# Seams of an mLSTM kernel in another order, gate products beside other products, x prepared by quarter

**Trace summary.** The page is one execution under the profiler, slowest core; times in us unless marked ns, Lnnn a source line. Parts: engine busy times, 40 slices in busy tenths (PEclk is TensorE's granted clock), DMA queues, the critical chain, the costliest instruction groups (busy, mean ns, idle before and its releaser), DMA issues.

```text
span 1691.1 us, 29469 instructions
## 1 busy us (share of the span) xinstructions
PE 1661.6 (98%) x11873; PEld 1593.3 (94%) x11873; DVE 1079.6 (64%) x2080; ACT 804.6 (48%) x1339; POOL 298.0 (18%) x574
## 2 busy tenths in 40 slices
PE   7999999999998999999999999999999999999998
PEld 6999999999997999999999989999999998999998
DVE  5856655655557868768687698566436636563755
ACT  4545344544554534435344445455444554545443
POOL 1102220122132322223222212021112000000000
PEclk9999999999999999999999999999999999999999
DMA  6546554655485766666666545366567654554533
GB/s 184 171 138 217 167 179 142 200 180 179 140 274 170 216 226 180 227 188 210 231 188 224 189 159 183 113 210 203 159 212 261 196 160 153 171 181 156 161 110 109
DMA packets 244232, 309.26 MB, mean 183 GB/s; under 512 B 14008, under 2 KB 219600, under 8 KB 244096
## 3 DMA queue, kind: packets, MB, share of 16 engines
q1 hardware_dynamic: 214352, 215.32, 41.7%
q0 software_dynamic: 29200, 91.23, 15.8%
q10 hardware_dynamic: 544, 0.82, 0.2%
HBM read 260.53 MB, written 46.79 MB: 182 GB/s over the span
## 4 chain that ended last, share of the span: by engine, by line
PE 89%; DVE 5%; ACT 3%; issue 1%; DMA 1%; SPq 0%; ACTq 0%; DVEq 0%
PE acc L177 24%; PE acc L178 24%; PE acc L179 24%; PE aux L1437 3%; PE aux L1288 2%; PE aux L1410 2%; DVE w_lo L157 1%; PE aux L1293 1%; ACT w_hi L152 1%; DMA raw<-in_a_w_in 1%; PE aux L1267 1%; PE aux L2679 1%; PE aux L1444 1%; PE aux L1456 1%; PE aux L2086 1%
## 5 line engine op out<-in xcount | busy, mean ns | idle before, releaser
L157 DVE TENSOR_TENSOR w_lo<-raw,w_hi 128x1024 fp32r<-128x1024 f32 x400 | 485.7, 1221 | 379.3 <-ACT w_hi L152 377.8
L177 PE MATMUL acc<-xg_hi,w_hi 128*128 128x304 f32 x1536 | 473.7, 308 | 2.3 <-issue 1.7
L179 PE MATMUL acc<-xg_hi,w_lo 128*128 128x304 f32 x1536 | 465.1, 303 | 0.0
L152 ACT ACTIVATE w_hi<-raw 128x1024 fp32r<-128x1024 f32 x400 | 414.0, 1055 | 106.7 <-PE acc L179 80.3
L178 PE MATMUL acc<-xg_lo,w_hi 128*128 128x304 f32 x1536 | 464.3, 302 | 0.0
L177 PEld LDWEIGHTS acc<-xg_hi,w_hi 128*128 128x128 f32 x1536 | 290.6, 189 | 4.6 <-issue 1.8
L178 PEld LDWEIGHTS acc<-xg_lo,w_hi 128*128 128x128 f32 x1536 | 291.6, 190 | 0.9
L179 PEld LDWEIGHTS acc<-xg_hi,w_lo 128*128 128x128 f32 x1536 | 291.0, 189 | 0.0
L104 POOL TENSOR_TENSOR cell<-cell 1x1 f32<-1x1 f32 x159 | 73.3, 461 | 1119.7 <-DVE xc_lo L868 322.6
L177 PE MATMUL acc<-xb_hi,w_hi 128*128 128x288 f32 x512 | 156.3, 305 | 0.9 <-DVE w_lo L157 0.9
L177 PE MATMUL acc<-hz_hi,w_hi 128*128 128x304 f32 x512 | 156.1, 305 | 0.4 <-DVE zs L929 0.4
(11 more groups left out here) (499 smaller groups left out, 3005.8 us busy)
## 6 DMA issues: line engine op xcount, KB each, us to landing
raw<-in_a_w_in SPq DMA_DIRECT2D x128, 512.0 KB, 3.9
raw<-in_a_w_out SPq DMA_DIRECT2D x64, 512.0 KB, 4.4
raw<-in_w_kvf SPq DMA_DIRECT2D x64, 512.0 KB, 4.6
raw<-in_b_w_in SPq DMA_DIRECT2D x64, 512.0 KB, 4.6
raw<-in_b_w_out SPq DMA_DIRECT2D x32, 512.0 KB, 3.5
raw<-in_a_wq SPq DMA_DIRECT2D x16, 512.0 KB, 3.8
raw<-in_a_wk SPq DMA_DIRECT2D x16, 512.0 KB, 3.6
raw<-in_a_wv SPq DMA_DIRECT2D x16, 512.0 KB, 4.9
```

Of the source, the lines that this page charges most:

```text
L152: act.activation(w_hi[:, s, :, :], raw[:, s, :, :], ACT.Copy).then_inc(hi_made, 1)
L157: dve.tensor_tensor(w_lo[:, s, :, :], raw[:, s, :, :], w_hi[:, s, :, :].bitcast(F32), ALU.subtract).then_inc(lo_made, 1)
L177: pe.matmul(acc[b][:, 0:width], wh, x_hi[:, k0 + k, :], start=st, stop=False)
L179: mm = pe.matmul(acc[b][:, 0:width], wl, x_hi[:, k0 + k, :], start=False, stop=last and k == 3)
```

**Old kernel.**

| what | before |
|---|---|
| median of the timed runs | 1692.38 us |
| profiled execution | 1692.91 us |
| its span | 1691.1 us |
| TensorE matmul busy | 1661.6 us (98%) |
| VectorE busy | 1079.6 us (64%) |
| ScalarE busy | 804.6 us (48%) |
| GpSimd busy | 298.0 us (18%) |
| mean DMA rate | 183 GB/s |
| granted TensorE clock, mean | 0.995 |

**Reference program.**

```python
xm, z = jnp.split(rmsnorm(x, norm_g) @ w_in, 2, axis=-1)
xc, new_buf = causal_conv(xm, conv_buf, conv_w, conv_b)
xc = jax.nn.silu(xc)
q = jnp.einsum('blhd,hde->blhe', xc_h, wq)
k = jnp.einsum('blhd,hde->blhe', xc_h, wk) * (A_HEAD_DIM ** -0.5)
v = jnp.einsum('blhd,hde->blhe', xm_h, wv)
gates = (g_in @ w_gate + b_gate).astype(jnp.float32)   # g_in: q, k, v of all heads side by side
ig, lf = gates[..., :A_HEADS], jax.nn.log_sigmoid(gates[..., A_HEADS:])
# per block and head: d and a from cumulative sums and running maxima of the gates
s = jnp.einsum('bhtd,bhsd->bhts', q, k) * d
num = jnp.einsum('bhts,bhse->bhte', s, v) + a[..., None] * jnp.einsum('bhtd,bhde->bhte', q, C)
den = jnp.sum(s, axis=-1) + a * jnp.einsum('bhtd,bhd->bht', q, n)
h = num / jnp.maximum(jnp.abs(den), jnp.exp(-m_t))[..., None]
C_new = decay[..., None, None] * C + jnp.einsum('bhs,bhsd,bhse->bhde', w, k, v)
h = head_layernorm(h, out_g) + skip * xc
x = x + (h * jax.nn.silu(z)) @ w_out
```

**Modification.** Four places change. At the start, the short rows of x (meta tokens, the end of the prompt, the sample) load as a first quarter, a second quarter and a half, the second quarter no longer behind the landing of the first; chunk 1 is asked for ahead of the second quarter of x; GpSimd asks for the parameters after five blocks are transposed, and for gate weights after all; blocks of x are turned as 2, 3, 3, 2, 2 beside the first five chunks in place of 4, 3, 3, 2, and for the first two chunks VectorE and ScalarE take them ahead of a later chunk's split. The parameters are turned ahead of the last two blocks. Before the last head, the gate products of head 6 stand behind four z chunks; those of head 7 are split, with q and k ahead of the pairs and v behind them. In the outputs of a head, the products of the old state stand ahead of the waits for the pairs and values. For the last head, D stands one step earlier, and K one step later, behind N.

```diff
-        TURN0, BESIDE0 = range(0, 4), {0: range(4, 8), 1: range(8, 11), 2: range(11, 14), 3: range(14, 16)}
+        TURN0, BESIDE0 = range(0, 4), {0: range(4, 6), 1: range(6, 9), 2: range(9, 12), 3: range(12, 14), 4: range(14, 16)}
...
-        END_OUT = {0: "E", 1: "P", 2: "Q", 3: "V Z D", 4: "O K", 6: "T0 T1",
+        END_OUT = {0: "E", 1: "P", 2: "Q D", 3: "V Z", 4: "O", 5: "K", 6: "T0 T1",
                    7: "T2 T3 S0 S1 H0 H1 S2 S3 H2 H3 S4 S5 S6 n S7"}
         END_BEFORE = {5: "N"}
...
-            FIRST = ("x0", 0, "x1", 1, 2, "x2", 3, "x3")
+            FIRST = ("x0", 0, 1, "x1", 2, "x2", 3, "x3")
...
             ends_load(0, slice(0, D // 4))
+            ends_load(1, slice(D // 4, D // 2))
             act.wait_ge(rms_dve, 1)
             act.activation(sq_junk[:, 0:2], ones[:, 0:2], ACT.Copy)
             act.wait_ge(x_in[0], 80)
-            ends_load(1, slice(D // 4, D))
+            ends_load(2, slice(D // 2, D))
             own = Own(act, act_own)
...
-                    for b, count in enumerate((80, 80, 32, 32)):
+                    for b, count in enumerate((80, 80, 80, 32)):
...
             for n in range(8):
+                if n < 2:
+                    high_x(BESIDE0[n])
                 high_part(act, Count(n + 2))
-                high_x(BESIDE0.get(n, ()))
-                if n in (1, 2, 3):
-                    squares(n - 1)
+                if n > 1:
+                    high_x(BESIDE0.get(n, ()))
+                for t in {2: (0,), 3: (1, 2)}.get(n, ()):
+                    squares(t)
                 if n == 3:
                     mean_squares()
                 if n == 4:
...
             low_part(dve, Count(1))
             for n in range(8):
+                if n < 2:
+                    parts_of(BESIDE0[n])
                 low_part(dve, Count(n + 2))
-                if n in BESIDE0:
+                if n > 1 and n in BESIDE0:
                     parts_of(BESIDE0[n])
                 if n == 3:
                     mean_eps()
...
-                own.done(dve.tensor_tensor(aq_head[:, :, 16:TAIL], q_new[:, h.value, :, :],
-                                           a_row[:, h.value, :].unsqueeze(1).to_broadcast([P, HT, DEC]), ALU.mult))
+                dve.tensor_tensor(aq_head[:, :, 16:TAIL], q_new[:, h.value, :, :],
+                                  a_row[:, h.value, :].unsqueeze(1).to_broadcast([P, HT, DEC]),
+                                  ALU.mult).then_inc(aq_made, 1)
...
                 wait(dve, p_lo_made, h + 1)
+                wait(dve, aq_made, h + 1)
                 own.wait()
...
+            def last_taken(steps):
+                for _, _, tile in steps:
+                    for u in (tile, tile + 1):
+                        wait(pe, acc_free[u.turn(4)], u.rounds(4) + 1)
+
+            def gate_products(h, sources=(0, 1, 2)):
 
 
                 wait(pe, wg_landed, (h + 1).times(48))
-                for g, src in enumerate((q_T, k_T, v_T)):
+                for g in sources:
                     for d in range(HT):
                         r = 32 * d
-                        mm = pe.matmul(gate_sum[r:r + 32, 0:T], wg_in[:, HT * g + d, :], src[:, d, :],
+                        mm = pe.matmul(gate_sum[r:r + 32, 0:T], wg_in[:, HT * g + d, :], (q_T, k_T, v_T)[g][:, d, :],
                                        start=h.a == 0 and g == 0, stop=h.a == LAST and g == 2, skip_group_check=True,
                                        tile_position=(0, r))
-                mm.then_inc(gates_made, 1)
+                if 2 in sources:
+                    mm.then_inc(gates_made, 1)
...
-                        pe.wait_ge(x_in[k // 4], 80 if k < 8 else 32)
+                        pe.wait_ge(x_in[k // 4], 80 if k < 12 else 32)
...
-                turn_x(BESIDE0.get(n, ()))
-                if n == 4:
+                if n != 4:
+                    turn_x(BESIDE0.get(n, ()))
+                else:
                     pe.wait_ge(par_in, 16 * 8)
-                    pe.wait_ge(taken, KD)
+                    pe.wait_ge(taken, KD - 2)
                     for r, (c0, m) in enumerate([(0, 128), (128, 96), (224, 96), (336, 64)]):
                         mm = pe.transpose(aux[1][:, c0:c0 + m], rows[0:m, r, :], ident[0:m, 0:m])
                     mm.then_inc(par_turned, 1)
+                    turn_x(BESIDE0[n])
...
-                    gate_products(Count(LAST - 1))
                 post(Count(LAST - 1), (2 * j, 2 * j + 1))
                 x_products(n, j, tile)
+            gate_products(Count(LAST - 1))
             for n, j, tile in last_qkv:
                 qkv_products(Count(LAST), n, j, tile)
             for n, j, tile in last_z[4:]:
                 if j == 4:
-                    tokens_taken(Count(LAST))
-                    gate_products(Count(LAST))
-                    post(Count(LAST), (0, 1, 2, 3))
+                    last_taken(last_qkv[0:4])
+                    gate_products(Count(LAST), (0, 1))
+                    post(Count(LAST), (0, 1))
+                    last_taken(last_qkv[4:6])
+                    gate_products(Count(LAST), (2,))
+                    post(Count(LAST), (2, 3))
                 if j == 5:
                     fold_gates()
...
-                    pe.wait_ge(g_cols, 2)
-                wait(pe, p_lo_made, h + 1)
-                wait(pe, v_lo_made, h + 1)
+                    pe.wait_ge(gates_folded, 1)
+                    pe.wait_ge(g_dve, 1)
+                wait(pe, aq_made, h + 1)
                 wait(pe, C_landed, (h + 1).times(16))
                 wait(pe, n_taken, h)
 
@@ -1395,6 +1414,10 @@
                     mm = pe.matmul(aux[3][r:r + DEC, :], aq[:, d * TAIL + 16:(d + 1) * TAIL], C_in[:, d, :], start=True,
                                    stop=True, tile_position=(0, r))
                 mm.then_inc(old_ready, 1)
+                if (h.a, h.b) == (0, 0):
+                    pe.wait_ge(g_cols, 2)
+                wait(pe, p_lo_made, h + 1)
+                wait(pe, v_lo_made, h + 1)
...
             gate_rows = i["a_w_gate"][0].rearrange("(g h k p) c -> g h p k c", g=3, k=HT, p=P)
+            pool.wait_ge(turned, 5)
             for _, src, t, r0, n in PARAMS:
...
             own.done(pool.memset(wg_in[:, :, 16:32], 0.0))
             own.wait()
+            pool.wait_ge(taken, KD)
             gates_in(Count(0))
-            pool.wait_ge(taken, KD)
```

More of the change, by code:

```diff
@@ L337, in trunk @@
          v_hi_made, vt_hi_made, v_lo_made, k_hi_made, kt_hi_made, k_lo_made, den_ready,
-         den_taken, den_in, old_ready, old_hi_made, old_lo_made, n_ready, n_taken, var_ready, root_made, gated, hz_hi_made, hz_ready,
+         den_taken, den_in, aq_made, old_ready, old_hi_made, old_lo_made, n_ready, n_taken, var_ready, root_made, gated, hz_hi_made, hz_ready,
          head_set, pads_set) = (sem("m_" + n) for n in (
@@ L341, in trunk @@
              "v_hi_made", "vt_hi_made", "v_lo_made", "k_hi_made", "kt_hi_made", "k_lo_made",
-             "den_ready", "den_taken", "den_in", "old_ready", "old_hi_made", "old_lo_made", "n_ready", "n_taken", "var_ready", "root_made",
+             "den_ready", "den_taken", "den_in", "aq_made", "old_ready", "old_hi_made", "old_lo_made", "n_ready", "n_taken", "var_ready", "root_made",
              "gated", "hz_hi_made", "hz_ready", "head_set", "pads_set"))
@@ L1258, in tokens_taken @@
                     wait(pe, acc_free[b], h.times(4) + (5 if not last or b < 2 else 4))
-            def gate_products(h):
+            def last_taken(steps):
[3 more added lines that the diff above has]
+            def gate_products(h, sources=(0, 1, 2)):
                 wait(pe, wg_landed, (h + 1).times(48))
-                for g, src in enumerate((q_T, k_T, v_T)):
+                for g in sources:
                     for d in range(HT):
                         r = 32 * d
-                        mm = pe.matmul(gate_sum[r:r + 32, 0:T], wg_in[:, HT * g + d, :], src[:, d, :],
+                        mm = pe.matmul(gate_sum[r:r + 32, 0:T], wg_in[:, HT * g + d, :], (q_T, k_T, v_T)[g][:, d, :],
                                        start=h.a == 0 and g == 0, stop=h.a == LAST and g == 2, skip_group_check=True,
                                        tile_position=(0, r))
-                mm.then_inc(gates_made, 1)
+                if 2 in sources:
+                    mm.then_inc(gates_made, 1)
             def fold_gates():
```

**Predicted.** TensorE, busy for 98% of the span, was taken to bound the kernel. Terms of 2.5 + 0.9 + 1.8 + 1.5 + 1.5 = 8.2 us, about 7 of it kept, gave 1685.4 us, range 1681.0 to 1689.5.

**Effect.** About level: a run takes 0.25% less time than it did.

The changed kernel takes 1689.88 us (median of 12 runs, 1688.97 to 1690.74), the kernel before in 12 runs 1694.24 us (1692.04 to 1695.91). The ratio is 0.9975 with a 95% interval of 0.9967 to 0.9982: 4.2 us faster by the ratio (4.4 by the medians), clear of noise, but some 60% of what was forecast.

| | before | after |
|---|---|---|
| span | 1691.1 us | 1687.2 us |
| TensorE busy, 11873 products in both | 1661.6 us | 1657.5 us |
| span less busy: TensorE idle | 29.5 us | 29.7 us |
| mean granted clock | 0.995 | 0.999 |

What follows compares the result with a forecast made beforehand.

Steps and rivals of the forecast that it cites:

- The start: Before a block of x at the start: TensorE's 2.5 us wait goes, and about 0.9 us of lost clock comes back.
- The warning that ScalarE's squares and splits follow closely: At the start: closing one idle stretch may lay bare another, as ScalarE's squares and splits follow closely; no separate size.
- xc_lo: Before the last head's q, k and v: head 6's gate products cover TensorE's 0.8 us wait for xc_lo.
- The second wait for v_T: Before the last head's q, k and v: the q and k gates and the pairs cover this 1.0 us wait.
- The first head's outputs: At the first head's outputs: 1.94 us of old-state products move into the 3.8 us wait for pairs, about 1.5 us.
- The last head: At the last head's 2.6 us wait for normed rows: low keys move behind VectorE's norm, gaining about 1.5 us.
- The clock: Around the wait at the start: granted clock averaged 0.84 over 11 us, about 1.8 us lost, 0.9 us coming back.
- the 1.2 us kept back from the sum of 8.2: Whole kernel: about 7 of 8.2 us kept, as one idle stretch closed tends to lay bare another.
- The rival: Late parameters hold the fifth chunk's transposes, later gate sum lengthens decays before first head: some 4 us each, about 1696; slower 0.03.

Runs made afterwards that it cites:

- the first four experiments: Kernel before with only the start changed, 1689.79 us; only turning and taking of x, 1691.28; changed kernel with last head's table as before, 1687.16; only K late, 1688.36.

**Why the prediction was wrong.**

The main cause of the measured gain is TensorE's granted clock, to which the prediction gave 0.9 us. The idle time on which it built the rest came out level: what the start saved went into new waits. Measured, TensorE was idle for 29.5 us before and 29.7 us after, while its same 11873 products took 1657.5 us in place of 1661.6, and the mean granted clock rose from 0.995 to 0.999. In the kernel before TensorE fell to the lower of its two levels behind three waits: the granted clock was 0.83 in the 10 us from 20, 0.73 in those from 515, and 0.83 in those from 1000, and 0.50 in each window of 2 us from 514 to 520; in the changed kernel it was 1.00 in all of these. What this is worth is shown by the kernel before in its old order, with nothing but unread products put into those three waits: it took 1690.47 us against 1694.73, ratio 0.9975, which is the ratio of the whole change.

The clock is most of the gain and not all of it. Over the 30 executions of the kernel before that ran beside the experiments, a straight line gives 0.9 us less span for each 0.001 of mean clock; the twelve of the changed kernel lie 0.0036 higher in clock and 4.5 us lower in span, so an estimate from that line puts 3.3 us to the clock and 1.2 us to all else (the clock is read to 0.001 only). At the same mean clock of 0.998 the spans are 1690.2 and 1690.7 us before, and 1688.0 to 1688.2 after.

The gain's largest source is the start: the kernel before with the start alone changed took 1689.79 us, the changed kernel 1689.88. By the same estimate 1.7 of the 4.2 us of span that the start gained are the clock's. The other parts of the change raised the clock further and paid for it in waits: from that kernel to the changed one TensorE's busy time fell from 1660.3 to 1657.5 us, and its idle time rose from 27.7 to 29.7.

The Trainium skill states in "TensorE: Matmul & The Clock Gate", section "What's actually happening", that TensorE's clock is either 1.2 or 2.4 GHz and is set by how busy the engine has been of late. The filled waits agree.

Point by point:

- **The start, 2.5 us of idle time and 0.9 us of clock, together 3.4.** Right in kind and close in size: a lead of 3.05 us at chunk 8, and of 2.43 with the start alone changed. The way there was rougher. The lead at chunk 5 was 4.6 us, for the wait went whole (2.48 us) and chunk 1 took 3.45 us in place of 4.98, so the clock there was worth 1.5 us, not 0.9. Then 1.6 us went back, nearly all of it in chunk 6: new waits for a low part of x (xg_lo, 0.44 us) and for the diagonal of row scales (diag, 0.31), a longer one for the weights' low part (w_lo, 0.81 in place of 0.68), and products that came further apart between them. The warning that ScalarE's squares and splits follow closely named the place; that the squares' order was the cause did not hold, since with the squares spread over three chunks only 0.3 us came back.
- **xc_lo, 0.8 us.** Right: the wait is gone, and the lead rose from 3.05 us at chunk 8 to 3.78 us at the folding of the gates.
- **The second wait for v_T, 1.0 us, covered by the q and k gates and the pairs.** Wrong. TensorE waited 0.98 us for the copy of the pairs' products out of PSUM (S_st) instead. The step looked at TensorE's order alone; VectorE's order has the copy of the gate sum ahead of the copies of the pairs, and splitting the gates put the sum's end behind the pairs.
- **The first head's outputs, 1.5 us, by moving 1.94 us of old-state products into the wait.** Right in size (3.78 to 5.22 us of lead, 1.4 us), and right in kind, though not as reckoned. The 1.94 us that were to fill the wait were 1.06 us of work at half rate, and at full clock TensorE was idle for 4.35 us there in place of 3.85: 2.57 us for the pairs, 0.48 for the low old rows, 1.30 for the normed rows. The outputs from old state to sums took 8.77 us before, and 9.61 us less 3.05 us of waits, so 6.56 us, after. But the full clock was not needed for the gain. From the folding of the gates to the first head's new sums the kernel before took 65.84 us and the changed kernel 64.40. With the same new order, the clock fell behind this wait in the profiled execution of two variants (the last head's order as before; the squares of x spread over three chunks), and this stretch still took only 64.63 us in both. In the old order with the wait filled it took 64.53. So the move alone gave 1.2 us, the clock alone 1.3, and both together 1.4.
- **The last head, 1.5 us, by moving K (the low keys) behind the norm.** This is the step that failed outright: the lead fell by 1.3 us there, from 5.21 to 3.92. The norm did come sooner; the wait for it shrank from 2.60 to 0.68 us. But D (the sums), moved ahead of V (the low values), held those (1.32 us of wait), and K (the low keys), moved behind the norm, stood ahead of the skip work (3.08 us of waits). With the old order of D, V and K for this head the changed kernel took 1687.16 us, and with D alone back in place 1688.36 us, against 1689.88; both times lie inside the forecast range. From the new sums of the head before the last to those of the last head the changed kernel took 49.62 us, and 48.25 with D back in place, at full clock both; the kernel before took 48.33, and 47.89 with its waits filled. So D cost 1.4 us, and K behind the norm gained nothing beyond the clock where 1.5 us were expected. The prediction named D nowhere, and priced what K left but not where it went.
- **The clock.** It was given one term of 0.9 us at the start. The falls at 515 and 1000 us had no term; filling the waits before them shortened the stretches around the two by 1.3 and 0.4 us. Left out in the other direction was that idle time would reappear elsewhere; the 1.2 us kept back from the sum of 8.2 was far too little for it.
- **The rival, parameters landing late and a longer chain of decays, some 4 us each, about 1696 us.** It did not come: the parameters' transposes followed chunk 4 without a wait, and the first head's outputs began 5.9 us sooner than before (510.91 against 516.83 us at the first product of values and pairs). Its sum does not come out either: twice 4 us on the forecast of 1685.4 is 1693.4.

The measured 1689.88 us lie 0.4 us above the range. The kernel before measured 1694.24 us over twelve runs where the first three gave 1692.38; counted from the time before, the forecast was a gain of 7.0 us with a range of 2.9 to 11.4, and 4.2 us came by the ratio. So the slower base is what puts the time outside the range, while the gain fell short by the steps above.

**What to carry to other kernels.**

Where TensorE is busy 98% of the span, split what a wait costs into the idle time and the stretch at lower clock behind it, and read the second from the length of the products that follow; here filling three such waits gained 4.3 us, as much as the whole change. To find out what the second is worth, fill the wait with products that nobody reads. A fall in busy time at equal idle time is not enough: at the first head's outputs the move alone gained 1.2 us though the clock fell there. And where work is moved in one engine's fixed order, price what now stands behind it: the sums, the low keys and the gate sum each moved a wait rather than removing it.

**What the runs showed of the hardware.**

In the kernel before, the granted clock fell behind waits of 2.5 us, though the kernel is otherwise busy throughout: behind the 2.48 us before x at the start it was 0.66 in the 5 us from 21, and products of 304 columns came every 0.25 us in place of 0.14. The window of the kernel before:

```profile
21.00:26.00 5.00, 5.00 (x25) 4.99 (x25) 3.96 (x7) 2.48 (x4) 0.00 (x0) 0.66 0.92 288
```

But the length of the wait does not decide it alone. Behind the waits of 2.5 to 2.8 us in the first head's outputs the clock stayed at 1.00 in the profiled executions of the changed kernel and of the one with only K late; with the last head's table as before it was 0.80 and 0.86 in the two windows of 10 us from 505, and with the squares spread 0.85 and 0.98, though the code around is the same. The same kernel differs between runs: beside the first four experiments the kernel before took 1691.63 to 1695.92 us in 18 runs, with a mean clock of 0.994 to 0.998, while with its waits filled the clock was 0.999 or 1.000 in all seven runs. The Trainium skill states in the same section of "TensorE: Matmul & The Clock Gate" that the number of products at the lower rate at a kernel's start varies from run to run. The profiles here show such differences in mid-kernel too: behind the waits of 2.5 and 2.8 us just named, 13 and 6 products of 512 columns took 0.62 or 0.63 us in place of 0.40. What decides in a single execution whether the clock falls stays open here.
